# Two gated panels of a short convolution: own tokens unsplit on TensorE, the two tokens in front on VectorE, and the panels moved to the front of their stage

**Profiler page.** One profiled execution on the slowest core, in us unless ns is written; L12 is line 12 of the kernel. 1 busy time (PEld: TensorE's weight loads), 2 busy tenths in 40 slices (PEclk: granted clock), 3 DMA queues, 4 the chain that ended last, 5 costly groups with the idle time before them and its releaser, 6 DMA issues.

```text
span 506.7 us, 6082 instructions; the slowest of 8 cores (497.2 to 506.7 us)
## 1 busy us (share of the span) xinstructions
PE 464.4 (92%) x2296; PEld 309.8 (61%) x2296; DVE 302.2 (60%) x478; ACT 163.2 (32%) x269; POOL 115.1 (23%) x55
## 2 busy tenths in 40 slices
PE   0866998999998999799999999989999999999995
PEld 0454786877776887466555666666555575765341
DVE  1889999898799847112333378996746644221112
ACT  3661435443433341002111325553122221132112
POOL 0046687764797860000000000000000000000000
PEclk9989899999999999989999999999999999999998
DMA  8999999999999967999999999999999999997893
GB/s 216 323 331 334 302 271 336 284 305 274 305 311 312 310 203 183 292 341 321 314 341 337 302 289 324 333 324 327 312 304 331 339 313 306 342 316 235 238 358 109
DMA packets 47175, 151.33 MB, mean 299 GB/s; under 512 B 5493, under 2 KB 6533, under 8 KB 46636
## 3 DMA queue, kind: packets, MB, share of 16 engines
q1 hardware_dynamic: 46924, 150.68, 93.7%
q10 hardware_dynamic: 192, 0.27, 0.1%
q0 software_dynamic: 32, 0.01, 0.0%
HBM read 150.39 MB, written 0.55 MB: 298 GB/s over the span
## 4 chain that ended last, share of the span: by engine, by line
PE 60%; DMA 14%; DVE 11%; issue 6%; POOL 3%; SPq 3%; ACT 2%; DVEq 0%; ACTq 0%
DMA w_raw<-stream 13%; PE bank L731 11%; PE bank L596 11%; PE bank L597 9%; PE bank L598 9%; DVE w_raw L1176 8%; PE bank L752 6%; PE bank L742 2%; DVE w_lo L1122 2%; POOL w_lo L1442 2%; DMA rel<-rel_bias 2%; PE bank L641 1%; PE bank L607 1%; SPq L571 1%; POOL h_lo L1447 1%
## 5 line engine op out<-in xcount | busy, mean ns | idle before, releaser
L935 ACT ACTIVATE w_hi<-w_raw 128x512 fp32r<-128x512 f32 (+6 forms) x92 | 73.2, 798 | 175.5 <-DMA w_raw<-stream 161.6
L1122 DVE TENSOR_TENSOR w_lo<-w_raw,w_hi 128x512 fp32r<-128x512 f32 (+2 forms) x58 | 49.3, 857 | 80.5 <-ACT w_hi L935 80.1
L1442 POOL TENSOR_TENSOR w_lo<-w_raw,w_hi 128x896 fp32r<-128x896 f32 (+7 forms) x34 | 84.0, 2476 | 37.1 <-ACT w_hi L935 37.1
L596 PE MATMUL bank<-w_hi,h_hi 128*128 128x512 f32 (+1 forms) x192 | 73.0, 380 | 1.9 <-DVE w_lo L1122 1.9
L597 PE MATMUL bank<-w_lo,h_hi 128*128 128x512 f32 (+1 forms) x192 | 68.8, 359 | 0.0
L598 PE MATMUL bank<-w_hi,h_lo 128*128 128x512 f32 (+1 forms) x192 | 68.7, 358 | 0.0
L731 PE MATMUL bank<-w_raw,xo_mix 128*64 128x512 f32 (+2 forms) x288 | 66.2, 561 | 1.1 <-DMA w_raw<-stream 1.1
L596 PEld LDWEIGHTS bank<-w_hi,h_hi 128*128 128x128 f32 x192 | 36.4, 190 | 27.8 <-issue 18.8
L596 PE MATMUL bank<-h_hi,w_hi 128*128 128x512 f32 x112 | 44.6, 398 | 3.8 <-POOL w_lo L1442 2.0
L598 PE MATMUL bank<-h_hi,w_lo 128*128 128x512 f32 x112 | 43.7, 390 | 0.0
L597 PE MATMUL bank<-h_lo,w_hi 128*128 128x512 f32 x112 | 43.7, 390 | 0.0
(11 more groups left out here) (203 smaller groups left out, 600.2 us busy)
## 6 DMA issues: line engine op xcount, KB each, us to landing
w_raw<-stream SPq DMA_DIRECT2D x224, 512.0 KB, 9.6
w_raw<-stream SPq DMA_DIRECT2D x34, 256.0 KB, 9.7
w_raw<-stream SPq DMA_DIRECT2D x18, 448.0 KB, 10.1
x_sb<-x SPq DMA_DIRECT2D x4, 1024.0 KB, 12.2
w_raw<-stream SPq DMA_DIRECT2D x7, 384.0 KB, 6.0
w_raw<-stream SPq DMA_DIRECT2D x8, 274.0 KB, 8.3
w_raw<-stream SPq DMA_DIRECT2D x8, 262.0 KB, 8.5
bias_t<-t_rows SPq DMA_DIRECT2D x6, 128.0 KB, 6.5
```

The costliest lines, as they stand in the source:

```text
L596: pe.matmul(dst, a_hi, b_hi, start=first, stop=False)
L935: act.activation(split(w)[0], raw(w), ACT.Copy).then_inc(hi_done, 1)
L1122: dve.tensor_tensor(lo, raw(w), hi.bitcast(F32), ALU.subtract).then_inc(lo_done, 1)
L1442: pool.tensor_tensor(lo, raw(w), hi.bitcast(F32), ALU.subtract).then_inc(pool_lo, 1)
```

**Old kernel.**

| | before |
|---|---|
| median of 3 runs | 507.76 us (507.68 to 507.84) |
| the profiled execution's own time | 509.0 us |
| its span in the profile (slowest core) | 506.7 us |
| PE / DVE / ACT / POOL busy | 92% / 60% / 32% / 23% |
| moved by DMA | 151.33 MB, mean 299 GB/s |
| chain that ended last | PE 60%, DMA 14%, DVE 11% |

**Computes.**

```python
def _short_conv(u, gate_b, gate_c, conv_w):
    y = gate_c * u
    s = y.shape[1]
    yp = jnp.pad(y, ((0, 0), (CONV_WIDTH - 1, 0), (0, 0)))
    z = sum(conv_w[j] * yp[:, j:j + s] for j in range(CONV_WIDTH))
    return gate_b * z
...
proj = h @ w_in[l]
(u_a, gb_a, gc_a, z_a, ...) = _split_columns(proj)
y_a = _short_conv(u_a, gb_a, gc_a, conv_w[l])
```

**Patch.** The `u` and `gc` panels become the first two own panels; the z panel that came first takes their place. They are no longer split: TensorE multiplies the 64 own tokens as in the other own panels. VectorE multiplies the unit's columns with the two tokens in front, one partition's value of `xo_mix` at a time, and sums over the slices into `halo_sum`, still spread over the 128 partitions. After a panel's last unit a `halo_turn` sums it over the partitions: eight TensorE matmuls against a column of ones. A slot of these panels is loaded again only when VectorE (`halo_used`) and TensorE have both used it. `w2` no longer shares its place with `qf`, and `spread_own` is applied to the first stage as well.

```diff
 OWN_PANELS = [
-    (Z_F, 512, [("z", CT + i) for i in range(4)]),
+    (U_A, 512, [("u", i) for i in range(CT)]),
+    (GC_A, 512, [("gc", i) for i in range(CT)]),
     (Z_F + 512, 512, [("z", CT + 4), ("z", CT + 5), ("qn", 0), ("qn", 1)]),
     (Q_N + 256, 512, [("qn", i) for i in range(2, 6)]),
     (G_N, GATES + 256, [("z", CT + HF), ("z", CT + HF + 1)]),
-    (U_A, 512, [("u", i) for i in range(CT)]),
-    (GC_A, 512, [("gc", i) for i in range(CT)]),
+    (Z_F, 512, [("z", CT + i) for i in range(4)]),
...
-    units += weave(panel(0)[1:], [("cmp", (q,), 4 * CMP_HID) for q in range(16)],
-                   [u for j in range(QN_LAST + 1) for u in own(j)], gate(GATES_TAIL, GATES_A))
+    units += spread_own(weave(panel(0)[1:], [("cmp", (q,), 4 * CMP_HID) for q in range(16)],
+                              [u for j in range(QN_LAST + 1) for u in own(j)], gate(GATES_TAIL, GATES_A)))
...
-    return kind in ("first", "early", "tile", "panel") or kind == "own" and where[0] in (U_PANEL, GC_PANEL)
+    return kind in ("first", "early", "tile", "panel")
...
+HALO_AHEAD = 2
...
-                        if j in (U_PANEL, GC_PANEL):
-                            mm = exact(dst[0:HALO, 0:n], own3[:, k, :, 0], own3[:, k, :, 1], hi[:, ws], lo[:, ws],
-                                       k == 0, k == KT - 1)
-                        else:
-                            rows = slice(k % 2 * OWN, (k % 2 + 1) * OWN)
-                            mm = pe.matmul(dst[rows, 0:n], xo_mix[:, k, 0:OWN], raw(w)[:, ws], start=k < 2, stop=k >= KT - 2)
+                        rows = slice(k % 2 * OWN, (k % 2 + 1) * OWN)
+                        mm = pe.matmul(dst[rows, 0:n], xo_mix[:, k, 0:OWN], raw(w)[:, ws], start=k < 2, stop=k >= KT - 2)
...
+            def halo_turn(a):
+
+                pe.wait_ge(halo_used, HALO_UNITS * (a + 1))
+                for t in range(CT):
+                    for r in range(CW - 1):
+                        n = t * (CW - 1) + r
+                        mm = pe.matmul(TURNED[:, n:n + 1], halo_sum[:, a, r, t * P:(t + 1) * P], ones[:, 0:1],
+                                       start=True, stop=True)
                 mm.then_inc(turn_mm, 1)
...
+            def halo(w):
+
+                u = WEIGHTS[w]
+                j, k0, step, n = LOADS[u][1]
+                a = (U_PANEL, GC_PANEL).index(j)
+                dve.wait_ge(raw_in[u % NRAW], RAW_AT[u])
+                if HALO_OF[w] > 0:
+                    dve.wait_ge(halo_used, HALO_OF[w])
+                for k in range(k0, k0 + step):
+                    src = raw(w)[:, (k - k0) * n:(k - k0 + 1) * n]
+                    for r in range(CW - 1):
+                        by = xo_mix[:, k, OWN + r:OWN + r + 1]
+                        dst = halo_sum[:, a, r, :]
+                        if k == 0:
+                            ins = dve.tensor_scalar(dst, src, by, None, ALU.mult)
+                        else:
+                            ins = dve.scalar_tensor_tensor(out=dst, in0=src, scalar=by, in1=dst, op0=ALU.mult, op1=ALU.add)
+                    if k < k0 + step - 1:
+                        fence(ins)
+                ins.then_inc(halo_used, 1)
...
                 for ahead in ISSUE[w]:
                     lo_half(ahead)
+                for ahead in range(N_FIRST if w == N_FIRST else w + HALO_AHEAD, w + HALO_AHEAD + 1):
+                    if ahead in HALO_OF:
+                        halo(ahead)
```

More of the change, by code:

```diff
@@ L96 @@
 ]
-QN_LAST, GATE_PANEL, U_PANEL, GC_PANEL, GB_PANEL, ZA_PANEL = 2, 3, 4, 5, 7, 8
+QN_LAST, GATE_PANEL, U_PANEL, GC_PANEL, GB_PANEL, ZA_PANEL = 3, 4, 0, 1, 7, 8
 NOP = len(OWN_PANELS)
@@ L204, in spread_own @@
             between = units[before[-1] + 1:n] if before else units[:n]
-            if not any(u[0] == "panel" for u in between):
-                later = [u for u in range(n, len(units)) if units[u][0] == "panel"]
+            if not any(u[0] in ("panel", "cmp") for u in between):
+                later = [u for u in range(n, len(units)) if units[u][0] in ("panel", "cmp")]
                 if later:
@@ L257 @@
         ISSUE[max(N_FIRST - 1, _w - LOOK, SPLIT_W[_s - NSPLIT] + 1)].append(_w)
+HALO_AHEAD = 2
+HALO_W = [w for w, u in enumerate(WEIGHTS) if LOADS[u][0] == "own" and LOADS[u][1][0] in (U_PANEL, GC_PANEL)]
+HALO_OF = {w: n for n, w in enumerate(HALO_W)}
+HALO_UNITS = len(HALO_W) // 2
 HALF_END = last_of("out", lambda a: a[1] == 0)
@@ L285, in plan_tasks @@
         at(OWN_END[j], "own_stage", j)
-        at(OWN_END[j] + TURN_LAG, "own_turn", j)
-        at(OWN_END[j] + TURN_LAG + TAKE, "own_take", j)
+        lag = TURN_LAG
+        if j in (U_PANEL, GC_PANEL):
+            at(OWN_END[j] + lag, "halo_turn", (U_PANEL, GC_PANEL).index(j))
+            lag += 1
+        at(OWN_END[j] + lag, "own_turn", j)
+        at(OWN_END[j] + lag + TAKE, "own_take", j)
         if any(kind == "z" for kind, _ in OWN_PANELS[j][2]):
@@ L300, in plan_tasks @@
     for tap in range(CW):
-        at(OWN_END[GC_PANEL] + TURN_LAG + TAKE + 1 + tap, "conv_tap", tap)
+        at(OWN_END[GC_PANEL] + TURN_LAG + TAKE + 2 + tap, "conv_tap", tap)
     at(max(PANEL_END[2], OWN_END[-1]) + 1, "logf")
@@ L336 @@
 assert END_AFTER < NL
-TURNS = ("own_turn", "hid_turn", "cmp_kv", "cum", "gate_row", "turn")
+TURNS = ("halo_turn", "own_turn", "hid_turn", "cmp_kv", "cum", "gate_row", "turn")
 TURN = {task: n for n, task in enumerate(t for w in sorted(TASKS) for t in TASKS[w] if t[0] in TURNS)}
@@ L397, in layer_program @@
         g_rows = at("g_rows", [KT, P], F32, end_of["c_bc"] - 4 * D)
-        (xo_mix, own3), o_late = row([("xo_mix", [P, KT, HALO], F32), ("own3", [P, KT, HALO, 2], F32R)], o)
+        (xo_mix, halo_sum), o_late = row([("xo_mix", [P, KT, HALO], F32), ("halo_sum", [P, 2, CW - 1, S], F32)], o)
         (kf, cum_T, head_rows, causal), o2 = row(
@@ L419, in layer_program @@
         qf = at("qf", [P, HF, OWN], F32, o)
[L420 to L423, removed]
+        o = o_conv
+        (w2, qn, zs, ze, bias_t, kf_early, ks, kw), o = row(
+            [("w2", [P, 2, 2, HD], F32), ("qn", [P, HN, OWN], F32),
              ("zs", [P, KT, OWN], F32), ("ze", [P, CT * OWN], F32),
@@ L476, in layer_program @@
                              "early_out", "ada_used", "lo_done", "xT_dve", "pe_set"))
-        kv_dve, own_lo, panel_dve, hid_done, silu_done, nmx_done, p_done, f_abs, logf_done = (
-            sem(n) for n in ("kv_dve", "own_lo", "panel_dve", "hid_done", "silu_done", "nmx_done",
+        kv_dve, panel_dve, hid_done, silu_done, nmx_done, p_done, f_abs, logf_done = (
+            sem(n) for n in ("kv_dve", "panel_dve", "hid_done", "silu_done", "nmx_done",
                              "p_done", "f_abs", "logf_done"))
@@ L481, in layer_program @@
             sem(n) for n in ("y_ready", "mix_read", "y_gained", "y_scale", "fin_done"))
-        pool_lo, h_ready, turned = (sem(n) for n in ("pool_lo", "h_ready", "turned"))
+        pool_lo, h_ready, turned, halo_used = (sem(n) for n in ("pool_lo", "h_ready", "turned", "halo_used"))
         block = ctx.enter_context(nc.Block())
@@ L549, in load @@
                 if u >= NRAW:
+                    if W_OF.get(u - NRAW) in HALO_OF:
+                        sp.wait_ge(halo_used, HALO_OF[W_OF[u - NRAW]] + 1)
                     if u - NRAW in A_OF:
@@ L720, in unit @@
                             pe.wait_ge(own_staged, j)
-                        if j in (U_PANEL, GC_PANEL):
-                            pe.wait_ge(own_lo, 1)
                     dst = bank[O_BANK]
@@ L761, in own_turn @@
                     src = staged[:, c0 + t * P:c0 + (t + 1) * P]
[L762 to L765, removed]
+                    mm = pe.transpose(TURNED[:, t * P:(t + 1) * P], src, ident)
                 if j == GATE_PANEL:
@@ L768, in own_turn @@
                                    start=True, stop=True)
+                mm.then_inc(turn_mm, 1)
+            def halo_turn(a):
[5 more added lines that the diff above has]
+                                       start=True, stop=True)
                 mm.then_inc(turn_mm, 1)
@@ L900, in _ @@
                             pe.wait_ge(turned, use)
-                    if name == "own_turn":
+                    if name == "halo_turn":
+                        halo_turn(i)
+                    elif name == "own_turn":
                         own_turn(i, use)
@@ L981, in own_mix @@
                 by = {"scale": mod_sc[:, k:k + 1], "bias": mod_sh[:, k:k + 1]}
-                act.activation(own3[:, k, :, 0], xo_T[:, k, :], ACT.Identity, **by)
                 act.activation(xo_mix[:, k, :], xo_T[:, k, :], ACT.Identity, **by).then_inc(own_hi, 1)
@@ L1041, in _ @@
                             act.wait_ge(turn_mm, TURN["own_turn", i - 1] + 1)
-                        n, rows = OWN_PANELS[i][1], HALO if i in (U_PANEL, GC_PANEL) else P
-                        act.activation(staged[0:rows, 0:n], bank[O_BANK][0:rows, 0:n],
-                                       ACT.Copy).then_inc(own_staged, 1)
```

(34 more changed lines are left out.)

**Forecast.** TensorE and full DMA engines were taken to bound the kernel, with VectorE about level in the first stage. A 2 us loss there, against gains of 1 to 2 and 3 to 4 us, made 3 us less: 504.8 us, range 500 to 511.

**Outcome.** Change in run time: +4.6%.

The change made the kernel slower: the ratio to the kernel before is 1.0457, with a 95% interval of 1.0428 to 1.0487. The times behind it are 530.5 and 531.98 us against 507.7 to 509.4 us.

The account below looks back on a forecast made before the run.

Parts of the forecast that it names:

- the stretch from 300 us: 300 to 345 us, where two conv panels begin: without their splits no wait for VectorE, 1 to 2 us gained there.
- That they held it: Stretch from 300 us: the DMA engines, carrying the same bytes, also hold it, so only 1 to 2 us are gained.
- another 3 to 4 us: Later in the kernel, where TensorE alone set the pace: 3 to 4 us more gained.
- The 4 us that TensorE was to save on balance: TensorE: 8.3 us saved on 16 unsplit units, 4.5 us added by summing turns, about 4 us less net.
- about level with TensorE and the DMA engines in the first stage: First stage, two of three own panels: 63 us of VectorE work in 60 us, for a loss of perhaps 2 us.
- The price: VectorE, first stage: 64 multiply-adds over 512 columns at near 0.69 us each, 44 us.
- The summing turns: TensorE: two turns of eight fp32 matmuls, two pieces each, 32 weight loads of 0.14 us, 4.5 us added.
- The rival: 205 to 260 us: full VectorE delivers low halves late, ring stops loads; 5 us lost, 511 us; chance of slower 0.29.

**Why the prediction was wrong.**

The prediction was 504.8 us with a range of 500 to 511 us; the kernel took 531 us. The main cause of the loss is the new order of the panels: by itself, with the old split arithmetic and no add on VectorE, it took 521 us, 13 of the 23 us. The multiply-adds on VectorE are the second cause: without nearly all of them the changed kernel took 521 us, 10 less. The order lets VectorE and ScalarE stand, in program order, behind the low half of a split unit whose transfer has only just been issued. It also puts three turns of own panels (TensorE transposes a finished panel into a PSUM bank that VectorE then empties) on the same units as turns of attention jobs, so that TensorE waits for a bank that the standing VectorE has yet to empty. With split units prepared three units ahead in place of five and the attention jobs three units later (called both remedies below), all multiply-adds kept, the change took 511.5 us (one time): 20 of its 23 us were gone.

- **That the stretch from 300 us would no longer wait for VectorE, and 4 to 6 us would be gained behind it: this step failed.** It took a lower busy time for a shorter wait. VectorE's work between 300 and 345 us did fall from 39.5 to 26.7 us, but what TensorE waits for is when VectorE comes to an instruction, and VectorE came late while idle: from 355.5 to 359.9 us it stood for the end of a 7.2 us transfer and its rounding, then made the low half, and only then freed the bank. The stage from the 98th weight unit to the last own unit grew from 146 to 163 us on the slowest core (145.0 to 158.3 us as the mean of the cores). With the new order alone it took 157.1 us in the mean, so the order accounts for nearly all of that.
- **The same step was too high even without the stalls.** With both remedies the stage took 146 us, as before, with the DMA engines 0.98 busy at 317 GB/s. That they held it had been said; that TensorE alone set the pace in enough of it for another 3 to 4 us was not borne out. The 4 us that TensorE was to save on balance did not show in its busy time either: on core 5 it was 462.8 us over the whole kernel both before and with both remedies. The granted clock was a little lower there (0.984 against 0.991), and no run separates the two.
- **That VectorE would be about level with TensorE and the DMA engines in the first stage, for a loss of perhaps 2 us: mis-sized.** The price was near (0.71 us each in the chain, 0.69 us forecast), and VectorE was full where it was expected, 18.46 of 20 us from 220 us on. But leaving out nearly all adds brought the changed kernel from 531 to 521 us, and the 98th weight unit then ended 7 us earlier in the mean of the cores. On the slowest core TensorE waited ahead of that unit 3.3 us for low halves and 2.8 us for VectorE to empty the bank at a turn. With both remedies in place the adds are not to be seen in the times: 511.5 us with them, 510.7 and 512.4 us for the new order without them. In the traces the 98th unit then still ends 2 us later with them than without (299.0 against 297.1 us, means of six cores, the same in both), which is the size forecast. The gains of the remedies do not add: 15 us by the shorter look-ahead, 10 us by the later jobs, 20 us by both.
- **The summing turns were sized nearly rightly:** the two that add up the products over the partitions kept TensorE busy for 3.9 us, against 4.5 us forecast.
- **The rival was too mild.** Adds that fill VectorE, a late low half and a stopped ring were named, with 5 us lost there and 511 us in all. For that stretch it was near, as the adds cost 7 us there. But two thirds of the loss (13 of 21 us in the mean of the cores) came behind it, in the stage from which work was taken.
- **The clock made each stall dearer.** After TensorE had waited 3.8 us, until 343.9 us, matmuls of 512 columns took 0.43 us and from 349.2 us on again 0.23 us, and over 345 to 440 us the granted clock was 0.92, where it had been 1.00. The Trainium skill (TensorE: Matmul & The Clock Gate, in Part 1) states two levels, 1.2 GHz for an idle engine and 2.4 GHz for a busy one; the trace agrees, as 0.43 us is near twice 0.23 us.
- **Standing in order.** The Trainium skill (PSUM — Partial Sum Buffer, "Engine vs sequencer instructions") calls the queues of ScalarE and VectorE strict FIFO. The trace agrees: the copy that frees the bank starts at 360.56 us, right where the low half that was queued ahead of it ends.

What stays open: about 4 us against the kernel before are left with both remedies, in the change and in the new order alone (ratio 1.0077). With both remedies on the change they lie mostly ahead of the 98th weight unit, which ends at 299.0 us in place of 296.5 us (means of these six cores), and TensorE waited 5.0 to 7.7 us for low halves between 195 and 300 us on these cores, before at most 2.4 us. That suggests that VectorE, still loaded with the adds there, is late; no run took the adds out with both remedies in place and the new arithmetic kept. For the new order with both remedies and the old arithmetic no run tells where they lie. No run moved the jobs in the kernel before the change, where TensorE waited only 1.3 us for VectorE at a turn. That VectorE reaches its low halves just ahead of their transfers because of the ring's size was worked out from the order and the landing times; no run changed the ring.

**What to carry to other kernels.**

When units of work change places in a kernel whose engines follow one fixed order, list again what falls on the same step: which two users of one buffer now meet, and how many loads ahead each engine waits. Work taken off an engine can free a limit that kept it from running too far ahead, and then it stands, idle, in front of what others need. A busy share that falls is a gain only if the chain shows that the engine was waited for because of its work.

**What was not expected of the hardware.**

- The multiply-add with two SBUF operands of 512 fp32 columns took 748 ns as an instruction and 710 ns each in a chain of pairs, and a low half of the same size 689 ns: the second operation and the scalar per partition cost little.
- With the new arithmetic and the panels fifth and sixth as before, TensorE once waited 10.6 us for VectorE and was busy 12.35 of 23 us between 322 and 345 us; the granted clock of that stretch was 0.70, the lowest of any stretch looked at here.
